# Delta stage: the 64x64 products of the 32-row join issued ahead of all its 128x128 products

### What is the reference?

```
lmat = jnp.where(pos[:, None] > pos[None, :], jnp.einsum('nbhid,nbhjd->nbhij', kb, kc) * decay, 0.0)
rhs = jnp.concatenate([vc * bc[..., None], kb * jnp.exp(gc)[..., None]], axis=-1)
sol = lax.linalg.triangular_solve(lmat, rhs, left_side=True, lower=True, unit_diagonal=True)
...
def step(s, inp):
    v_new = u_i - jnp.einsum('bhcd,bhde->bhce', w_i, s)
    s_next = s * gl_i[..., None, None] + jnp.einsum('bhcd,bhce->bhde', kd_i, v_new)
    o = jnp.einsum('bhcd,bhde->bhce', qd_i, s) + jnp.einsum('bhij,bhje->bhie', qk_i, v_new)
    return s_next, o
```

### What was edited?

For k = 0 the eight 64x64 products of both directions go first, then the four 128x128 products of direction 0 and the four of direction 1. The waits for both directions' `t1` so come ahead of the first large product. The signals, two per join after each direction's last large product, keep their place and count. The join with k = 1 is written apart; its products and order stay as they were, and its wait for `low1` comes before the one for `t1`.

```
-                elif what == "join":
-                    for d in range(2):
-                        near, far = side_of(d), side_of(1 - d)
-                        pe.wait_ge(dl["t1"].sem, dl["t1"].at(2 * (2 * h + k) + d + 1))
...
-                        for t in range(4):
-                            m = at(d, h) + t
-                            if k == 0:
-                                pe.matmul(near_ps(d)[near, t, :], XT[g][near, m, near], T1[near, k, d, t, quad(3 * d)], start=True, stop=True)
-                                mm = pe.matmul(wide_join_ps(d)[:, t, :], T1[:, k, d, t, :], XT[g][:, m, :], start=True, stop=True)
...
+                elif what == "join" and k == 0:
+                    if h >= 2:
+                        pe.wait_ge(dl["o_taken"].sem, dl["o_taken"].at(h - 1))
+                    for d in range(2):
+                        near = side_of(d)
+                        pe.wait_ge(dl["t1"].sem, dl["t1"].at(4 * h + d + 1))
+                        for t in range(4):
+                            pe.matmul(near_ps(d)[near, t, :], XT[g][near, at(d, h) + t, near], T1[near, k, d, t, quad(3 * d)],
+                                      start=True, stop=True)
+                    for d in range(2):
+                        for t in range(4):
+                            mm = pe.matmul(wide_join_ps(d)[:, t, :], T1[:, k, d, t, :], XT[g][:, at(d, h) + t, :], start=True, stop=True)
+                        mm.then_inc(dl["uv"].sem, dl["uv"].tick())
```

More of the change, by code:

```diff
@@ L2217, in _ @@
                         mm.then_inc(dl["z"].sem, dl["z"].tick())
+                elif what == "join" and k == 0:
[11 more added lines that the diff above has]
+                        mm.then_inc(dl["uv"].sem, dl["uv"].tick())
                 elif what == "join":
+                    pe.wait_ge(dl["low1"].sem, dl["low1"].at(h + 1))
                     for d in range(2):
                         near, far = side_of(d), side_of(1 - d)
-                        pe.wait_ge(dl["t1"].sem, dl["t1"].at(2 * (2 * h + k) + d + 1))
[L2222 to L2225, removed]
-                        for t in range(4):
-                            m = at(d, h) + t
-                            if k == 0:
-                                pe.matmul(near_ps(d)[near, t, :], XT[g][near, m, near], T1[near, k, d, t, quad(3 * d)], start=True, stop=True)
-                                mm = pe.matmul(wide_join_ps(d)[:, t, :], T1[:, k, d, t, :], XT[g][:, m, :], start=True, stop=True)
-                            else:
-                                mm = pe.matmul(join_ps(d)[near, t, :], T1[far, k, d, t, near], XT[g][far, m, far], start=True, stop=True)
+                        pe.wait_ge(dl["t1"].sem, dl["t1"].at(4 * h + 2 + d + 1))
+                        for t in range(4):
+                            mm = pe.matmul(join_ps(d)[near, t, :], T1[far, k, d, t, near], XT[g][far, at(d, h) + t, far], start=True, stop=True)
                         mm.then_inc(dl["uv"].sem, dl["uv"].tick())
```

### What did one profiled run look like?

How to read it: one execution, slowest core, us unless ns; L and a number is a source line. 1 busy time by engine, 2 the same in 40 slices (tenths; PEclk the granted TensorE clock), 3 DMA queues, 4 the chain that set the end, 5 groups by cost and what they waited for, 6 DMA issues and landing times. The chain is left out here.

```text
span 2399.4 us, 25200 instructions
## 1 busy us (share of the span) xinstructions
PE 2168.0 (90%) x10420; PEld 1398.3 (58%) x10420; DVE 608.4 (25%) x1384; ACT 441.6 (18%) x842; POOL 224.6 (9%) x352
## 2 busy tenths in 40 slices
PE   8998899779998998889988999888879899988887
PEld 6844686568877755577766444333358754433334
DVE  3566330122211224743214111111012221111011
ACT  1223120122211335433212000000011210000001
POOL 2033000001010123100000000000000000000000
PEclk9999999889999899989888999999989899999998
DMA  7489534134432112110037999999934589999994
GB/s 241 142 358 405 207 135 155 36 121 143 145 126 70 69 37 71 36 36 1 1 141 320 427 427 427 428 427 428 415 135 144 242 345 427 428 427 428 427 428 190
DMA packets 103311, 575.46 MB, mean 240 GB/s; under 512 B 5345, under 2 KB 28474, under 8 KB 75034
## 3 DMA queue, kind: packets, MB, share of 16 engines
q1 hardware_dynamic: 101727, 570.59, 59.2%
q10 hardware_dynamic: 970, 2.23, 0.3%
q0 software_dynamic: 496, 0.97, 0.2%
HBM read 572.72 MB, written 1.05 MB: 239 GB/s over the span
## 5 line engine op out<-in xcount | busy, mean ns | idle before, releaser
L605 PE MATMUL linear_ps<-hT,ring 128*128 128x256 f32 x1216 | 269.2, 384 | 9.6 <-PEq L422 6.5
L2815 PE MATMUL ex_u<-ring_extra,ex_xt 128*64 128x512 f32 x1024 | 236.6, 617 | 36.6 <-DMA ring_extra<-in_w 36.6
L605 PEld LDWEIGHTS linear_ps<-hT,ring 128*128 128x128 f32 x1216 | 234.0, 193 | 44.6 <-issue 12.2
L2815 PE MATMUL ex_u<-ring,ex_xt 128*64 128x512 f32 x1024 | 232.0, 608 | 27.9 <-DMA ring<-in_w 26.5
L2815 PEld LDWEIGHTS ex_u<-ring_extra,ex_xt 128*64 128x64 f32 x1024 | 81.6, 142 | 189.2 <-issue 189.2
L2815 PEld LDWEIGHTS ex_u<-ring,ex_xt 128*64 128x64 f32 x1024 | 81.8, 140 | 174.6 <-issue 174.4
L1897 PE MATMUL dl_front<-dn_src,ring 128*128 128x256 f32 (+1 forms) x512 | 177.5, 503 | 2.4 <-DVE dp_cv L2064 2.4
L2920 DVE TENSOR_TENSOR ex_hid<-ex_sil,ex_u 128x512 f32<-128x512 f32 x32 | 34.8, 1086 | 498.1 <-PE ex_u L2815 498.1
L1321 PE MATMUL ffn_ps<-hT,ring 128*128 128x256 f32 x704 | 154.9, 384 | 5.9 <-PEq L480 5.9
L1321 PEld LDWEIGHTS ffn_ps<-hT,ring 128*128 128x128 f32 x704 | 135.6, 193 | 25.2 <-issue 6.3
L1897 PEld LDWEIGHTS dl_front<-dn_src,ring 128*128 128x128 f32 x512 | 100.0, 200 | 65.6 <-issue 57.9
(11 more groups left out here) (559 smaller groups left out, 2515.0 us busy)
## 6 DMA issues: line engine op xcount, KB each, us to landing
ring<-in_w SPq DMA_DIRECT2D x96, 2048.0 KB, 25.3
ring_extra<-in_w SPq DMA_DIRECT2D x92, 2048.0 KB, 25.5
ring<-in_ada_w SPq DMA_DIRECT2D x16, 2048.0 KB, 15.5
ring<-in_ffn_w_up SPq DMA_DIRECT2D x22, 1024.0 KB, 6.5
ring<-in_w_in SPq DMA_DIRECT2D x8, 2048.0 KB, 9.5
ring<-in_ada_w SPq DMA_DIRECT2D x16, 1024.0 KB, 15.1
ring<-in_w_in_a SPq DMA_DIRECT2D x8, 2048.0 KB, 8.5
ring<-in_w_in_b SPq DMA_DIRECT2D x6, 2048.0 KB, 18.3
```

The source lines that it names most:

```text
L605: mm = pe.matmul(ps[:, q % banks, 0:n], w[:, k, j * P:(j + 1) * P], src[:, k, 0:n], start=k == 0, stop=k == kc - 1)
L2815: mm = pe.matmul(u[H * a:H * a + H, i, :], xt[:, b, k, H * a:H * a + H], w[a][:, 512 * k:512 * k + 512], start=k == 0, stop=k == KC - 1, s ...
```

### What were the times without the change?

| what | before |
|---|---|
| median of 3 runs, lowest, highest | 2399.86 us, 2394.68 us, 2401.08 us |
| span of the profiled execution (its own time: first to last instruction) | 2399.4 us |
| TensorE busy, whole span | 2168.0 us, 90% |
| TensorE weight loads busy, whole span | 1398.3 us, 58% |
| VectorE, ScalarE busy | 608.4 us, 441.6 us |
| mean granted TensorE clock | 0.948 |

### What was predicted before the run?

TensorE was taken as the bound in the delta stage (busy 18.4 of 20 us); 2.2 us a head, 17.5 us for eight heads, with nothing taken back, led from about 2400 to 2382 us, range 2375 to 2391.

### What happened to the run time?

Change in run time: -1.1%.

| what | before | after |
|---|---|---|
| median | 2400.47 us (4 runs, 2394.68 to 2402.36) | 2370.22 us (4 runs, 2367.34 to 2376.26) |
| ratio, 95% interval | | 0.9889 (0.9875 to 0.9903), that is 26.6 us less (23.3 to 30.0) |
| span of the profiled execution | 2399.4 us | 2365.6 us |
| mean granted TensorE clock | 0.948 | 0.956 |

The spans are those of the traced executions alone: the one traced after is the shortest of its four.

The account below looks back on a forecast made before the run.

Parts of the forecast that it names:

- The join's price: Join of eight small and large pairs, delta stage: 5.08 us becomes about 2.9, 2.2 us a head, 17.5 us for eight.
- The cause of that price: In the join, seven pairs of tile-size changes go; steps 0.23 us small to large, 0.42 us large to small.
- Nothing took the gain back: Around the join: no wait takes back the 17.5 us; direction 0's results come earlier, the state product's input long before.
- heads at the lower clock: Delta-stage heads at the lower clock may gain some more or lose to a shift of the clock; no size given.
- its rival: Join: spacing from each product's own weights or output, or denser row lowers clock longer; stays 2400 us; within 0.3%: 0.05.

### Why was the prediction right in kind and too small?

The kernel became 26.6 us faster (ratio 0.9889, interval 0.9875 to 0.9903), 2370.22 us against a forecast of 2382 and a range of 2375 to 2391. The main cause is that TensorE lost time here at every change between 64x64 and 128x128 products, and that its granted clock fell to half at some of the joins in turns (small and large products issued alternately, as before) and at none of the joins in another order. In the trace the delta stage went from 181.5 to 156.1 us: 17.8 us are the shorter joins of eight heads, 7.7 us two stretches at half clock that no longer come.

**The join's price was right.** The prediction worked out 2.9 us for the new join in place of 5.08, and 17.5 us for eight heads. The join takes 2.72 us, a full-clock head 17.61 us in place of 19.97, and the eight heads gave 17.8 us. In part the sum came so near by luck: six heads gave 2.36 us in place of the 2.2 forecast, the first two, partly at the lower clock, only 1.91 and 1.72.

**The cause of that price was right.** It was put down to seven pairs of changes in tile size, as a large product began 0.23 us after a small one and a small one 0.42 us after a large one, where unmixed products follow one another at about 0.12 us (small) and 0.24 us (large), each of two instructions. Two runs bear it out. With the products still in turns but all made 128x128, the head took 18.37 us and the kernel 24.5 us less than before, although each small product then loaded four times the weights. With two small and two large products at a time, three pairs of changes more than in the new order cost 1.13 us a head, 0.38 each; the seven of the old order cost 2.36, 0.34 each. The Trainium skill, TensorEngine Tiling (Array Packing), section Tiling Modes, says that changing the tiling mode, not just the tile, drains TensorE. The traces agree in that each such change took time: 0.34 to 0.38 us for going there and back, in this float32 work; that a drain is what takes it they do not show.

**Nothing took the gain back.** The prediction found no wait that would. TensorE's next product, of the state chain, still follows the join without idle time, and a full-clock head shrank by 2.36 us, exactly what the join did (5.08 to 2.72).

**The step that failed: the clock was named and put at zero.** The prediction said that heads at the lower clock may gain some more or lose to a shift of the clock, and added no term for it; its rival even had a denser row make the clock fall for longer. The traces show the opposite. In the kernel before, the clock fell to half (1.2 GHz for 2.4) at two of six joins in turns of heads 2 to 7, about 4 us after the join began, and stayed there for 10.2 us; a head with such a stretch took 23.82 us in place of 19.97, so two of them cost 7.7 us. In the kernel after there was none. This is no chance: over eight traces of this stage in its several forms the clock fell at 8 of 18 joins in turns, and at none of 30 joins in another order or with all products of one size. With the turns left in heads 4 to 7 alone, all four were followed by a stretch at half clock, and the kernel took 2401.17 us, as much as before, so four heads of gain were eaten by two more stretches; with the turns in heads 0 to 3 alone there was none, and it took 2384.16 us. Nor is it the length of a head alone: with the parted order padded by repeated products to heads of 19.87 us, the clock stayed at full in heads 2 to 7 and the kernel still gained 10.1 us, about what two stretches (7.7 us) and 0.1 us a head come to. So the term left out was 7.7 us, and 17.8 + 7.7 = 25.5 us of the measured 26.6 are accounted for; the rest is within the interval of 23.3 to 30.0.

The row that could have shown it was at hand: the stretch from 1180 to 1200 us of the kernel before had a mean clock of 0.74, in a stage with the same work head after head, most of it at 1.00. Asking what TensorE did just before the fall would have found a join in turns. TensorE's busy share gives no warning there: in head 7 of the kernel before it was busy for all of the 4.60 us shown of the join in turns, as in the profile the single instructions last longer among products of another size (at full clock the median one of a large product 326 ns, against 275 in the new order). Nor does the number of instructions: there were 29 in those 4.60 us, and the clock fell, while at the end of the same stage there were 58 in 11.99 us, fewer per microsecond, with TensorE busy for 9.36 us of them, and the clock stayed at 1.00. The Trainium skill, TensorE: Matmul & The Clock Gate, Part 1: The HAM clock gate, says that the clock is throttled by default and released by recent activity, with two levels. The two levels are what these traces show (1.00 and near 0.5); that the falls come from too little activity in a join in turns would fit, but no run shows it.

**What stays open.** What in a join in turns brings the clock down: the changes of size and the fewer products in the same time went away together in every other order that was run. And which of these joins it falls at: with the same code the clock fell at heads 5 and 7 in one trace, at 6 and 7 in another, and over all traces at 8 of 12 joins in turns in heads 4 to 7 and at none of 6 in heads 2 and 3. The code ahead of the stage is the same in all these kernels, and the stage began anywhere from 1025.4 to 1034.5 us; the 6.0 us by which the new kernel's trace reached it sooner are not counted as the change's.

### What carries over to other kernels?

Order float32 products by tile size: a row of 64x64 products and a row of 128x128 products, each unbroken. If they must alternate, try the small ones at the large size, with zeros in the added rows (0.45 us a turn against 0.65 here). Where the granted clock dips in a stage of repeated work, compare a slow repetition with a fast one and look at what TensorE issued just before the fall; its busy share there may be full, as it was here. Then test whether the falls go with that pattern, by leaving it in some repetitions and taking it out of others. A change that takes it out may be worth its own saving and the dips besides, here 17.8 and 7.7 us.

### What did the runs show of the hardware that was not expected?

- The clock fell to half in the midst of a stretch in which the profile has TensorE busy all the time (5.07 us of 5.07), when the work was products of alternating sizes.
- Each such stretch lasted 10.2 us in these heads, though TensorE was busy for 9.90 of 10.20 us there, and cost 3.85 to 3.9 us.
- At the end of the stage of the kernel before, with unmixed 128x128 products and gaps between them (9.36 us busy of 11.99, 58 instructions), the clock stayed at 1.00.
- With turns only in the last four heads the falls came at every one of them, a whole head taking about 23.86 us; with turns in all heads they came at two of six, in both traces of it.
- A 128x128 product with 32 moving columns between other 128x128 products costs less than the 64x64 product it replaces: 0.45 against 0.65 us for a small and a large one together.
